# Experts of a sparse mixture served in order of load, each with its own capacity

### Which function is being tuned?

```python
def moe_swiglu(h, w_router, b_router, w_gu, w_down):
    hf = h.reshape(B * T, D)
    logits = (hf @ w_router) + b_router
    top_logit, top_idx = lax.top_k(logits, TOP_K)
    top_w = jax.nn.softmax(top_logit, axis=-1)
    combine = jnp.sum(jax.nn.one_hot(top_idx, N_EXPERTS) * top_w[..., None], axis=1)
    out = jnp.zeros_like(hf)
    for e in range(N_EXPERTS):
        out = out + combine[:, e:e + 1] * swiglu(hf, w_gu[e], w_down[e])

# mlstm_mixer: 3072 columns of q, k, v, o and 32 of gates (input and forget, two directions, 8 heads)
    z = h @ w_in + b_in
    q, k, v, o, gi, gf = jnp.split(z, cuts, axis=-1)
```

### What does the change do?

The experts are sorted by load on VectorE, and slot s serves the expert of rank 7 - s, with a capacity of 144, 152, 160, 168, 172, 180, 184 and 192. The queue that loads the weights waits for the routing and takes each expert's number from a register. The loops over experts are unrolled, the sparse branch stands first, and the gather of the first expert lies inside it. Where an expert has at most 32 rows past 128 (the first three slots), these run on four column groups of 128 columns. The gate slab becomes 32 columns, its contraction split over four column groups, summed and spread to rows by one more product; the logits are split over four groups too.

```diff
+SLOT_CAPS = (144, 152, 160, 168, 172, 180, 184, 192)
+SLOT_RANK = (7, 6, 5, 4, 3, 2, 1, 0)
+SLOT_ROW = tuple(sum(SLOT_CAPS[:_s]) for _s in range(NE + 1))
+REST_GROUPS = tuple(4 if _c - P <= 32 else 2 for _c in SLOT_CAPS)
...
-            with sp.Fori(0, NE) as e:
-                n0 = slab_n["sp"]
-                per = 15
+            sp.wait_ge(routes_ready, 1)
+            n0 = slab_n["sp"]
+            per = 15
+            for e in range(NE):
+                expert = sp.value_load(rows_i[0:1, 2 * CH + 1 + e:2 * CH + 2 + e], min_val=0, max_val=NE - 1)
                 for k in range(per):
                     slot = (n0 + k) % RING
                     sp.wait_ge(tiles_done, e * 30 + after[n0 + k - RING])
                     if k < ET:
-                        src = k8[bass.ds(e * ET + (105 + k), 1)].rearrange("a p n -> p (a n)")
+                        src = k8[bass.ds(expert * ET + (105 + k), 1)].rearrange("a p n -> p (a n)")
...
+            def gate_products():
+
+                slab_wait(pe, IN0)
+                for kt in range(KT):
+                    q = kt % 4
+                    for part, cols in enumerate((LO, HI)):
+                        m = pe.matmul(PS[32 * q:32 * q + 32, 6 + part, 0:HT], gates_in(IN0)[:, kt], hn[:, kt, cols], start=kt < 4, stop=kt > 3)
+                gates_pe.done(m, "parts")
+
+            def gate_spread():
+
+                pe.wait_ge(loaded, 48)
+                gates_act.wait(pe, "kept")
+                for part, cols in enumerate((LO, HI)):
+                    m = pe.matmul(PS[:, 6 + part, 0:HT], cst("gate_rows"), gate_parts[:, cols], start=True, stop=True)
+                gates_pe.done(m, "spread")
+
             def in_slab(k):
                 for name in SEVEN:
-                    bank_free(k, name, in_act, in_dve, KEPT_BY)
-                    if k == 0:
+                    bank_free(k - 1, name, in_act, in_dve, KEPT_BY)
+                    if k == 1:
                         tokens_wait(name, in_tok)
-                    m = one_of_seven(name, k, IN0 + k, hn, in_t, in_sums, normed(0, name, k == 0))
+                        if name == "P3":
+                            gate_products()
+                        if name == "P6":
+                            gate_spread()
+                    m = one_of_seven(name, k - 1, IN0 + k, hn, in_t, in_sums, normed(0, name, k == 1))
                     in_pe.done(m, name)
 
-            for k in range(IN_SLABS):
+            for k in range(1, IN_SLABS):
                 in_slab(k)
-                if k == 0:
-                    pe.wait_ge(loaded, 48)
+                if k == 1:
+                    gates_act.wait(pe, "forget")
...
             for kt in range(KT):
                 normed_wait(pe, 3, kt)
+                rows = slice(32 * (kt % 4), 32 * (kt % 4) + 32)
                 for lo, hi in HALVES:
-                    m = pe.matmul(psf[0:NE, lo:hi], wrouter[:, kt, :], hn2[:, kt, lo:hi], start=kt == 0, stop=kt == KT - 1)
+                    m = pe.matmul(psf[rows, lo:hi], wrouter[:, kt, :], hn2[:, kt, lo:hi], start=kt < 4, stop=kt > 3)
...
+            n0 = slab_n["pe"]
+            pe.wait_ge(routes_ready, 1)
             late_columns(11)
...
             dense = pe.value_load(rows_i[0:1, 2 * CH:2 * CH + 1], min_val=0, max_val=1)
-            with pe.If(dense):
...
+            with pe.If(1 - dense):
                 pe.wait_ge(hnt_ready, 2 * CH)
+                pe.wait_ge(placed, 1)
+                for i in range(4):
+                    for t in range(2):
+                        kt = 2 * i + t
+                        for c in range(CH):
+                            m = pe.matmul(PS[:, (1, 2, 6, 7)[i], t * 256:t * 256 + SLOT_CAPS[0]], hnt[:, c, kt * P:(kt + 1) * P], place[:, c, 0:SLOT_CAPS[0]],
+                                          start=c == 0, stop=c == CH - 1)
+                    m.then_inc(xg_t, 1)
...
+                                m = pe.matmul(PS[:, k % 4, t * CAP:t * CAP + cap], w[:, kt, t * P:(t + 1) * P], xe[:, kt, 0:cap],
+                                              start=kt == 0, stop=kt == KT - 1)
...
+                        def rest(f, half):
+                            for g in range(half * groups // 2, (half + 1) * groups // 2):
+                                at_p = g * P // groups
+                                m = pe.matmul(PS[at_p:at_p + cap - P, b, 0:width], hide[:, f, P:cap], down_part(slots, f, width * g, width),
+                                              start=f == 0, stop=f == ET - 1)
+                            return m
...
+                gate_up(0)
+                for e in range(1, NE):
+                    turn(e)
+                    down(e - 1)
+                    gate_up(e)
+                down(NE - 1)
...
+            link(dve.scalar_tensor_tensor(out=load_key, in0=PS[:, 1, 0:NE], scalar=float(NE), in1=code, op0=ALU.mult, op1=ALU.add))
+            link(dve.tensor_tensor(larger, load_key.unsqueeze(1).to_broadcast([P, NE, NE]), load_key.unsqueeze(2).to_broadcast([P, NE, NE]), ALU.is_gt))
+            link(dve.tensor_reduce(load_key, larger, AX.X, ALU.add))
+            link(dve.tensor_tensor(in_slot, load_key.unsqueeze(2).to_broadcast([P, NE, NE]), slot_ranks.unsqueeze(1).to_broadcast([P, NE, NE]), ALU.is_equal))
...
+            link(dve.tensor_tensor(slot_over, by_slot[:, 0], slot_caps, ALU.is_gt))
+            link(dve.tensor_reduce(chosen[:, 0:1], slot_over, AX.X, ALU.max))
```

More of the change, by code:

```diff
@@ L54 @@
 CAP = 192
+SLOT_CAPS = (144, 152, 160, 168, 172, 180, 184, 192)
+SLOT_RANK = (7, 6, 5, 4, 3, 2, 1, 0)
+SLOT_ROW = tuple(sum(SLOT_CAPS[:_s]) for _s in range(NE + 1))
+REST_GROUPS = tuple(4 if _c - P <= 32 else 2 for _c in SLOT_CAPS)
+YO_STORED = tuple(3 * 16 + sum(16 * (1 + _g) for _g in REST_GROUPS[:_s]) for _s in range(NE + 1))
 RING = 3
@@ L538, in build @@
         states_out = sem("states_out")
-        logits_rows, logits_copied, logits_full, comb_ready = sem("logits_rows"), sem("logits_copied"), sem("logits_full"), sem("comb_ready")
+        logits_pe, logits_copied, comb_ready = Steps(sem("logits_pe"), ["rows", "full"]), sem("logits_copied"), sem("comb_ready")
         hid_ready = sem("hid_ready")
@@ L727, in _ @@
             sp.wait_ge(ada_slab1_ready[0], 32)
-            for k in range(RING):
+            for k in (1, 0, 2):
                 in_load(k)
@@ L1569, in _ @@
             for c in range(CH):
-                m = pe.transpose(PS[:, 2, c * NE:(c + 1) * NE], logit_rows[0:NE, c * P:(c + 1) * P], cst("ident", slice(0, NE))[:, 0:NE])
-            m.then_inc(logits_full, 1)
+                m = pe.matmul(PS[:, 2, c * NE:(c + 1) * NE], logit_rows[:, c * P:(c + 1) * P], cst("expert_rows"), start=True, stop=True)
+            logits_pe.done(m, "full")
             pe.wait_ge(ada_copied, len(GROUPS))
@@ L1599, in _, with gate_up, turn, down @@
-            n0 = slab_n["pe"]
-            pe.wait_ge(ada_done, len(GROUPS))
-            pe.wait_ge(routes_ready, 1)
             dense = pe.value_load(rows_i[0:1, 2 * CH:2 * CH + 1], min_val=0, max_val=1)
-            with pe.If(dense):
+            with pe.If(1 - dense):
                 pe.wait_ge(hnt_ready, 2 * CH)
+                pe.wait_ge(placed, 1)
[6 more added lines that the diff above has]
+                    m.then_inc(xg_t, 1)
+                    if i == 0:
+                        pe.wait_ge(ada_done, len(GROUPS))
+                        pe.transpose(PS[0:2 * KT, 3, 0:P], mods[:, 1, 5].rearrange("p kt s -> p (kt s)"), cst("ident")).then_inc(xg_t, 1)
+                def gate_up(e):
+                    first, cap = e == 0, SLOT_CAPS[e]
+                    for k in range(ET):
+                        slot = (n0 + k) % RING
+                        pe.wait_ge(slab_ready[slot], e * 80 + 16 * ((n0 + k) // RING + 1))
+                        w = ring[:, slot, 0:KT * 256].rearrange("p (kt n) -> p kt n", kt=KT)
+                        pe.wait_ge(pair_used, e * ET + (max(k - 3, 0) + 1))
+                        if k == 0 and not first:
+                            pe.wait_ge(turned_dve, e)
+                            pe.wait_ge(turned_act, e * 2)
+                        for t in range(2):
+                            for kt in range(KT):
+                                if first and k == 0 and t == 0 and kt % 2 == 0:
+                                    pe.wait_ge(xe_dve if kt % 4 else xe_act, kt // 4 + 1)
+                                m = pe.matmul(PS[:, k % 4, t * CAP:t * CAP + cap], w[:, kt, t * P:(t + 1) * P], xe[:, kt, 0:cap],
+                                              start=kt == 0, stop=kt == KT - 1)
+                            m.then_inc(tiles_done, 1)
+                def turn(e):
+                    pe.wait_ge(xg_in, e * 48)
+                    pe.wait_ge(pair_used, e * ET + (9 - ET))
+                    for n, b in enumerate(TURN_BANKS):
+                        if n == 1:
+                            pe.wait_ge(yo_act, e * 2)
+                        if n == 2:
```

(204 more changed lines are left out.)

313 lines of the change are left out of this document (78 added, 235 removed).

### What did one profiled run look like?

One profiled execution on the slowest core, in us unless ns is written; L12 is line 12 of the kernel. 1 busy time (PEld: TensorE's weight loads), 2 busy tenths in 40 slices (PEclk: granted clock), 3 DMA queues, 4 the chain that ended last, 5 costly groups with the idle time before them and its releaser, 6 DMA issues.

```text
span 2609.7 us, 55289 instructions
## 1 busy us (share of the span) xinstructions
PE 2437.1 (93%) x24630; PEld 1857.7 (71%) x24630; DVE 1168.6 (45%) x2025; ACT 522.4 (20%) x1012; POOL 212.4 (8%) x142
## 2 busy tenths in 40 slices
PE   6999889999999989996989898989899999999995
PEld 3667566677776756764777777776789778977893
DVE  4534677654456246664667666737300000000013
ACT  3101221200000020002555555531200000000001
POOL 0001250000000000001222222220100000000000
PEclk9999999999999999997999999999999999999998
DMA  8751114322122112320000000003466566666564
GB/s 353 278 194 32 49 66 185 145 68 78 65 74 85 52 63 79 125 98 35 24 23 13 16 24 24 23 23 147 154 225 210 208 223 215 212 216 223 195 259 160
DMA packets 54847, 322.46 MB, mean 124 GB/s; under 512 B 8417, under 2 KB 12913, under 8 KB 23921
## 3 DMA queue, kind: packets, MB, share of 16 engines
q1 hardware_dynamic: 41824, 281.32, 29.9%
q10 hardware_dynamic: 9360, 21.25, 2.2%
q0 software_dynamic: 3456, 16.78, 1.7%
HBM read 289.95 MB, written 29.37 MB: 122 GB/s over the span
## 4 chain that ended last, share of the span: by engine, by line
PE 84%; DVE 9%; ACT 4%; issue 2%; DMA 2%; SPq 0%; POOL 0%; DVEq 0%; ACTq 0%; POOLq 0%
PE PS L1011 37%; PE PS L1667 18%; PE PS L1691 6%; PE PS L1692 3%; PE PS L1273 2%; PE PS L1341 1%; PE PS L974 1%; PE PS L1396 1%; PE PS L1465 1%; PE PS L678 1%; PE PS L1380 1%; DMA arena<-in_k 1%; PE PS L1108 1%; PE PS L1367 1%; PE PS L1449 1%
## 5 line engine op out<-in xcount | busy, mean ns | idle before, releaser
L1011 PE MATMUL PS<-arena,ring 128*128 128x320 f32 x2680 | 741.8, 435 | 18.9 <-DVE arena L2615 13.5
L1011 PEld LDWEIGHTS PS<-arena,ring 128*128 128x128 f32 x2680 | 508.8, 191 | 239.4 <-issue 17.5
L1667 PE MATMUL PS<-arena,ring 128*128 128x192 f32 x2816 | 462.7, 328 | 3.9 <-issue 3.9
L1667 PEld LDWEIGHTS PS<-arena,ring 128*128 128x128 f32 x2816 | 460.4, 191 | 6.8 <-issue 6.8
L2927 DVE TENSOR_TENSOR arena<-arena,PS 128x192 f32<-128x192 f32 x88 | 31.2, 355 | 429.8 <-ACT arena L2108 429.8
L1691 PE MATMUL PS<-ring,arena 128*128 128x512 f32 (+1 forms) x384 | 154.6, 559 | 0.0
L1011 PE MATMUL PS<-arena 128*128 128x320 f32 x536 | 151.1, 432 | 0.0
L1011 PEld LDWEIGHTS PS<-arena 128*128 128x128 f32 x536 | 101.8, 190 | 42.4
L1691 PEld LDWEIGHTS PS<-ring,arena 128*128 128x128 f32 x384 | 71.7, 190 | 73.6 <-issue 72.0
L2108 ACT ACTIVATE arena<-PS 128x192 f32<-128x192 f32 x88 | 29.1, 331 | 420.6 <-PE PS L1667 420.6
L913 POOL TENSOR_TENSOR arena<-arena,const 128x512 f32<-128x512 f32 (+1 forms) x24 | 22.0, 940 | 1057.4 <-DVE arena L2729 753.7
(11 more groups left out here) (366 smaller groups left out, 3053.9 us busy)
## 6 DMA issues: line engine op xcount, KB each, us to landing
ring<-in_k SPq DMA_DIRECT2D x145, 1024.0 KB, 4.9
arena<-in_k SPq DMA_DIRECT2D x47, 1024.0 KB, 11.3
ring<-in_exd SPq DMA_DIRECT2D x32, 1408.0 KB, 5.9
ring<-in_ffd SPq DMA_DIRECT2D x8, 1408.0 KB, 6.2
rkv_s<-arena ACTq DMA_DIRECT2D x24, 320.0 KB, 4.3
expert_rows<-arena POOLq DMA_DIRECT2D x4, 1536.0 KB, 10.4
x<-in_x SPq DMA_DIRECT2D x2, 2560.0 KB, 9.7
expert_rows<-arena ACTq DMA_DIRECT2D x8, 512.0 KB, 2.6
```

Of the source, the lines that this page charges most:

```text
L1011: m = pe.matmul(out, lhs[:, k], rhs[:, k], start=k == 0, stop=k == count - 1)
L1667: m = pe.matmul(PS[:, k % 4, t * CAP:(t + 1) * CAP], w[:, kt, t * P:(t + 1) * P], xe[:, kt], start=kt == 0, stop=kt == KT - 1)
```

### How long did it take before?

| | |
|---|---|
| median of 3 runs | 2611.6 us |
| profiled execution | 2611.45 us |
| its span | 2609.7 us |
| TensorE matmul busy | 2437.1 us (93%) |
| TensorE weight load busy | 1857.7 us (71%) |
| VectorE busy | 1168.6 us (45%) |
| ScalarE busy | 522.4 us (20%) |
| share of TensorE in the chain that ended last | 84% |
| gate/up products of the experts, line 1667 | 462.7 us busy |
| mean granted TensorE clock | 0.982 |

### What was expected?

The prediction took TensorE to bound the kernel where the change acts. Savings of 55, 14, 12, 3 and 3 us summed to 87 us less, giving 2525 us, range 2513 to 2542.

### Faster or slower?

The edit saved 2.6% of the run time.

The changed kernel took 2542.85 us (median of 4 runs, 2541.28 to 2545.65) against 2611.93 us of the kernel before: ratio 0.9738, 95% interval 0.9721 to 0.9755, so 69 us or 2.6% faster. The forecast was 2525 us with a range up to 2542 us: the direction came as forecast, but 18 us of the gain are missing.

A forecast was written before the change was run, and what follows sets the result against it.

The forecast's parts named there:

- Time per column is linear down to 144 columns: Expert gate/up products: weight loads don't bind shorter passes, so 184 fewer columns times 352 passes at 0.85 ns save 55 us.
- Four column groups run at once: Rows past 128 of three experts: 4.90 us per half becomes about 2.5, saving 14 us over six halves.
- The gate slab: Input projection: one slab of 15.27 us goes, 2.2 us of gate products and 1.1 us of spreading come; 12 us less.
- Gather, branch and logits: Before the first expert: narrower gather saves 3 us; branch moved ahead of the gather and earlier logits save 3 us together.
- gather and evictions cover that landing: First expert: its weights wait for the routing, but their landing is hidden; no cost was put on it.
- The added VectorE steps are mostly behind the first expert: VectorE's added steps: mostly hidden behind the first expert, with no cost given.
- A late down slab may cost 1 us here and there: Expert weights: traffic per us rises by a third at 144 columns; a late down slab may occasionally cost 1 us.
- The rival that the dense branch would be taken: Expert stage: one load exceeds its capacity, all 640 columns run for eight experts, about 4200 us; chance of slower 0.04.

### Why the forecast had the direction and missed the size

The main cause of the measured gain is the narrower passes. With all capacities put back to 192, and sorting, register addresses, gates and logits kept, the kernel took 2597.14 us against 2542.85: 0.9954 of the kernel before instead of 0.9738. With only the four column groups put back to two it took 2551.63 us, so most of these 54 us are the width. The main cause of the missing 18 us is 15.5 us of new waits of TensorE in the expert stage, which the forecast put at nothing.

- **Time per column is linear down to 144 columns.** 55 us were forecast, as weight loads would not bind the shorter passes. Gate/up products fell from 462.7 to 408.3 us busy, 54.4 us. The step held: with ScalarE's stall taken away, 352 passes took 43.8 us at 144 columns and 57.5 us at 192, 0.76 of the time for 0.75 of the columns. That the sizes agree within 1 us is partly luck: 3.1 us of the fall are not width, as the same products took 459.6 us with all capacities at 192. There the first expert's passes took 57.4 us; before, behind 3.85 us of idle, they took 60.4 us.
- **Four column groups run at once.** 14 us were forecast from the conditioning products; the rows past 128 fell from 79.5 to 65.2 us, 14.3 us. A half took 2.54 us where 88 passes of 128 columns one after the other would be 9.6 us at 0.85 ns per column, an estimate from the rows before. The Trainium skill, TensorE: Matmul & The Clock Gate, section Why this matters for your kernels, says that products with few weight columns run together when each lands in its own column group; the trace agrees, 3.8 times faster with four.
- **The gate slab.** 12 us were forecast; the low-rank products of the second layer's mixer, which follow a stretch that the change leaves alone, began at 1154.9 instead of 1166.4 us, 11.5 us. Of these 0.8 us came ahead of the input projection, which began at 38.34 instead of 39.12 us, so the slab is worth 10.7 us. Right within 2 us.
- **Gather, branch and logits.** 6 us were forecast for these; from the first logits product to the first gate/up product it is 37.83 us before and 30.25 after, 7.6 us. Right within 2 us.
- **The first expert's weights now wait for the routing, but "gather and evictions cover that landing": the step that failed.** For the first three slabs it held: TensorE came to them without a wait. What failed is that the sum put at nothing all that moves and waits beside them. The weights move beside the scatter of 5.2 MB, with which GpSimd writes the tokens to HBM, and from 1860 to 1870 us the transfer engines were busy all the time at 416 GB/s. The fourth slab came 2.3 us late. And, what the prediction never looked at, ScalarE's queue held a wait for the whole scatter, five issues of transfers and a table load ahead of its first activation, which empties TensorE's banks of PSUM. Before, the first product started 17.5 us after the scatter's first issue, the scatter had landed 0.4 us later, and four slabs of 5.2 us covered what ScalarE still had to do. In the changed kernel the first product starts 6.9 us after that issue, the scatter lands after 28.5 us instead of 17.9, and four slabs at 144 columns take 15.7 us. So TensorE filled its four banks and stood 8.2 us: 3.1 us until the scatter had landed, and 5.1 us for ScalarE's issues, the table load and the first activation and product. With the wait and the five transfers behind it put behind the sixth activation and nothing else changed the kernel took 2533.18 us, and the 8.2 us were gone. With three slabs (of a fixed expert) loaded before routing the scatter landed 0.9 us before the four banks were full, and 4.1 us of wait were left, all of it the issues, the table load and the first activation and product behind the landing.
- **"The added VectorE steps are mostly behind the first expert": not for the scatter.** It now waits for them, and its first issue comes 23.3 us after the first logits product instead of 20.4. It lands 13.5 us later after that product than before: 3.0 us of this are the later start, 10.6 us the slower transfers. What the 3.0 us cost in the end no run took apart.
- **"A late down slab may cost 1 us here and there": true of each, but nothing was taken off for them.** Behind the first expert's gate/up products five waits for slabs came to 5.0 us, none longer than 1.7 us. With two column groups in place of four they came to 0.6 us: the sum counted the four groups' gain on TensorE in full, and 4.4 us of it went back to the ring. On average the transfer engines had room, 0.74 busy at 260 GB/s from 1950 to 1987 us; what fell short is the 6 to 7 us from a free slot of the ring to its next landing.

The sum closes: forecast 69 us in the expert stage, 68.7 of TensorE work saved, 15.5 us of new waits (8.2 + 4.3 + 3.0) and 1.7 us of small rest leave the 51.5 us measured. Outside it 18 us were forecast and 17.6 us came. The wait for ScalarE and the late slabs are thus the missing gain, not a wrong rate per column. The rival that the dense branch would be taken did not come about.

### What carries over to other kernels?

When a stage gets shorter, redo the sum for whatever hid behind it: here four slabs of cover shrank from 20.9 to 15.7 us and an old wait in another engine's queue came out. A wait for a transfer belongs in an engine's queue just ahead of what needs the data, not ahead of work that others wait for; the issues and the table load behind such a wait count too, here 5.1 us of 8.2 with the first activation and product. Where a load starts to depend on a late decision, ask what else moves at that moment, and price a faster consumer of a ring by the time from a free slot to the next landing.

### What did the runs show of the hardware?

The transfer engines, 0.74 busy with 260 GB/s in the middle of this stage (1950 to 1987 us), were full for 20 us after routing. Windows of the changed kernel (window, length, TensorE, weight load, VectorE, ScalarE and GpSimd busy, clock, DMA share, GB/s):

```profile
1860.00:1870.00 10.00, 9.99 (x82) 9.77 (x80) 0.00 (x0) 0.00 (x0) 2.92 (x3) 1.00 1.02 416
1870.00:1880.00 10.00, 4.19 (x32) 3.97 (x32) 0.00 (x0) 0.00 (x0) 0.00 (x0) 1.00 0.99 390
1880.00:1890.00 10.00, 5.28 (x31) 5.31 (x32) 0.95 (x4) 2.12 (x5) 0.00 (x0) 0.66 0.72 265
```

Without weights beside it the scatter already took most of them (the kernel before, same columns):

```profile
1860.00:1870.00 10.00, 10.00 (x64) 9.93 (x63) 0.56 (x1) 1.25 (x3) 7.72 (x8) 1.00 0.92 364
```

So GpSimd's scatter and the loads of the other queue delayed each other. The scatter's ten transfers, us from issue to landing:

| kernel | shortest | median | longest |
|---|---|---|---|
| before, no weights beside the scatter | 4.3 | 4.5 | 6.2 |
| changed | 8.7 | 9.0 | 16.8 |
| changed, all capacities at 192 | 8.7 | 8.8 | 9.1 |
| changed, three slabs loaded before routing | 3.9 | 4.2 | 12.1 |

The median goes with the first three slabs, the longest with the refills of the ring: with 192 columns these start 5 us after the scatter's last issue, with 144 columns 0.5 us ahead of it. The loads of weights issued beside it landed in 8.7 us (median) against 4.9 us over the whole kernel. The Trainium skill, DMA: Bandwidth & Descriptors, section Issuing engines are not separate DMA queues, says that transfers started by different engines end up on the same 16 DMA engines and interleave; the trace agrees with these landings.

The wait also cost some clock. TensorE's granted clock was 1.00 of 2.4 GHz up to the stall and 0.66 in the window that holds its end, between the two levels of 1.2 and 2.4 GHz. The same 352 passes of 144 columns were 45.2 us busy here and 43.8 us in the kernel where ScalarE's wait stood later.
